# Last stage of a hybrid layer: three tiles summed on TensorE, their statistics on ScalarE, sample rows in 64-column pieces

### Which function is being tuned?

```python
hp = layer_norm(ALPHA * hp + hier_moe(hp, ...), ln2_g, ln2_b)   # 512 prompt rows
hs = layer_norm(ALPHA * hs + hier_moe(hs, ...), ln2_g, ln2_b)   # 8 sample rows
# hier_moe: y[row] = p0 * expert_a(row) + p1 * expert_b(row);  D_MODEL = 1024, LN_EPS = 1e-5
```

### What does the change do?

Tiles 2, 3 and 4 are summed by TensorE in PSUM: `h1` by the unit matrix, `G[k]` by diagonal matrices of `prob`, which VectorE makes in the expert stage. The `h1` part is issued right behind the last expert matmul, then 56 matmuls of the unit matrix by itself into bank 7, then the `G` parts as the gathers land. ScalarE takes sum, mean, squares and root of these tiles (two-pass statistics, 512 columns at a time); VectorE applies the result from PSUM. Tile 1 stays on VectorE. The 8 sample rows lie as 16 pieces of 64 columns on 128 partitions; their row sums cross partitions by a matmul with `same`. Gathers go out in the order 1, 2, samples, 3, 4, stores in the order 1, 2, 3, samples, 4. Three semaphores of earlier stages are merged into others.

```diff
+N_FINAL = 56
+        NCH = P // NSAMP
+        CHUNK = D // NCH
+        diag = cut(C1, 2, NBLK - 1, P)
+        banks_of = ((), (), (0, 1), (2, 3), (4, 5))
...
+                if b == 1:
+                    sp.dma_start(scr_p, prob[0:NSAMP, :, :].rearrange("p k t -> p (k t)")).then_inc(S["ds_out"], 16)
+                if b == 3:
+                    sp_sample_final(sp)     # hS, two rows of ln, probS: 64-column pieces on 128 partitions
...
-            for t in range(NT):
-                r, (a, b) = tile_rows(t), row_cols(t)
+            for t in range(1, NT):
+                a, b = row_cols(t)
                 for k in range(2):
-                    sp.dma_start(G[k][0:r, t, :], tokens_y[k, a:b]).then_inc(S[f"gt{t}"], 16)
+                    sp.dma_start(G[k][:, t, :], tokens_y[k, a:b]).then_inc(S[f"gt{t}"], 16)
+                if t == 2:
+                    for k in range(2):
+                        sp.dma_start(GS[k], sample_chunks(tokens_y[k, 0:NSAMP])).then_inc(S["gt0"], 16)
...
+        def pe_tokens(pe, t):
+            for n, bank in enumerate(banks_of[t]):
+                pe.matmul(pb[bank][:, :], ident, h1[:, t, 512 * n:512 * (n + 1)], start=True, stop=False)
+        def pe_final(pe):
+            def combine(t):
+                pe.wait_ge(S[f"gt{t}"], 32)
+                for n, bank in enumerate(banks_of[t]):
+                    for k in range(2):
+                        ins = pe.matmul(pb[bank][:, :], diag[:, k, t - 2, :], G[k][:, t, 512 * n:512 * (n + 1)],
+                                        start=False, stop=(k == 1))
+                    ins.then_inc(S["w_mm"], 1)
...
+            pe.wait_ge(S["fs_dv"], 1)
+            for t in range(2, NT):
+                pe_tokens(pe, t)
+            pe.wait_ge(S["y_ev"], 2 * NPAIR)
+            for _ in range(N_FINAL):
+                pe.matmul(pb[7][:, 0:P], ident, ident, start=True, stop=True)
+            combine(2)
+            over_chunks(sum_s, 2)
+            combine(3)
+            over_chunks(sq_s, 3)
+            combine(4)
...
         def act_final(act):
-            for t in range(NT):
-                act_root(act, NT + t + 1)
+            def stats(t):
+                cell = slice(2 * (t - 1), 2 * (t - 1) + 1)
+                after = slice(2 * (t - 1) + 1, 2 * (t - 1) + 2)
+                for n, bank in enumerate(banks_of[t]):
+                    act.wait_ge(S["w_mm"], NT + 2 * (t - 2) + n + 1)
+                    ins = act.activation(junk[:, n, :], pb[bank][:, :], ACT.Identity,
+                                         accum_out=part_s[:, cell if n == 0 else after])
+                act_link[0](ins)
+                act_link[0](act.activation(part_m[:, cell], part_s[:, cell], ACT.Identity, scale=-1.0 / D))
+                ins = act.activation(part_m[:, after], part_s[:, after], ACT.Identity, bias=part_m[:, cell], scale=-1.0 / D)
+                act_link[0](ins)
+                for n, bank in enumerate(banks_of[t]):
+                    ins = act.activation(junk[:, n, :], pb[bank][:, :], ACT.Square, bias=part_m[:, after],
+                                         accum_out=part_q[:, cell if n == 0 else after])
+                act_link[0](ins)
+                act_link[0](act.activation(part_v[:, cell], part_q[:, cell], ACT.Identity, bias=eps_s, scale=1.0 / D))
+                act.activation(part_v[:, after], part_q[:, after], ACT.Sqrt, bias=part_v[:, cell], scale=1.0 / D)\
+                   .then_inc(S["fv_ac"], 1)
+            act_root(act, NT + 1)
+            stats(2)
+            stats(3)
+            act.wait_ge(S["fs_dv"], 4)
+            act.activation(sd_s, var_s, ACT.Sqrt).then_inc(S["fv_ac"], 1)
+            stats(4)
...
+            def finished(t, roots):
+                after = slice(2 * (t - 1) + 1, 2 * (t - 1) + 2)
+                v.wait_ge(S["fv_ac"], roots)
+                for i, bank in enumerate(banks_of[t]):
+                    half = slice(512 * i, 512 * (i + 1))
+                    ins = v.scalar_tensor_tensor(h1[:, t, half], pb[bank][:, :], part_m[:, after], lnr[:, 3, half],
+                                                 ALU.add, ALU.mult)
+                link(ins)
+                link(v.reciprocal(part_r[:, after], part_v[:, after]))
+                v.scalar_tensor_tensor(h1[:, t, :], h1[:, t, :], part_r[:, after], lnr[:, 4, :], ALU.mult, ALU.add)\
+                 .then_inc(S["o_dv2"], 1)
...
-            gathered(0)
-            for t in range(1, NT):
-                gathered(t)
-                finished(t - 1)
-            finished(NT - 1)
+            gathered(1)
+            sample_sums()
+            norm_apply(v, h1[:, 1, :], P, NT + 1, lnr[:, 3, :], lnr[:, 4, :]).then_inc(S["o_dv2"], 1)
+            sample_squares()
+            finished(2, 1)
+            sample_variance()
+            finished(3, 2)
+            sample_finished()
+            finished(4, 4)
```

More of the change, by code:

```diff
@@ L309, in build @@
         G = [cut(RY, NT, D), cut(RYA, NT, D)]
+        NCH = P // NSAMP
+        CHUNK = D // NCH
+        hS, lnS, jS = cut(1200, CHUNK), cut(1264, 2, CHUNK), cut(1392, CHUNK)
+        probS, ones_of = cut(1456, 2, NT), cut(1466, NSAMP)
+        sum_s, mean_s, sq_s, var_s, sd_s, eps_s = (cut(1476 + 2 * i, 1) for i in range(6))
+        same = cut(1488, NSAMP, NCH)
+        GS = [cut(1616 + CHUNK * i, CHUNK) for i in range(2)]
+        diag = cut(C1, 2, NBLK - 1, P)
+        banks_of = ((), (), (0, 1), (2, 3), (4, 5))
+        part_s, part_m, part_q, part_v, part_r = (small[:, 16 + 8 * i:16 + 8 * i + 8] for i in range(5))
+        junk = cut(R1 + D, 2, 512)
         pb = [ctx.enter_context(nc.psum_tensor(f"bank{i}", [P, 512], F32)) for i in range(8)]
@@ L318, in build @@
         scr_h = nc.dram_tensor("scr_h", (2 * NTOKENS, D), F32).ap()
+        scr_p = nc.dram_tensor("scr_p", (NSAMP, 2 * NT), F32).ap()
         scr_y = nc.dram_tensor("scr_y", (2 * NTOKENS, D), F32).ap()
@@ L336, in build @@
                      "tr_mm tr_ev pre_pl cb_mm l_mm l_ac g_dv yd_mm yo_mm st_mm ht_pl h_dv ya_dv dx_pl yx_pl "
-                     "bct_mm bct_ev bcs_out ds_ac ds_out dd_in dcol_dv bcg_in0 bcg_in1 bcg_fr sh_ac sh_dv ysx_dv yst_mm yst_ev "
+                     "bct_mm bct_ev ds_ac ds_out dd_in dcol_dv bcg_in0 bcg_in1 bcg_fr sh_ac sh_dv ysx_dv yst_mm yst_ev "
                      "s_mm s_dv p_ac t_mm td_dv ta_ac pv_mm es_dv es_ac o_dv "
@@ L340, in build @@
                      "wt_in0 wt_in1 ln_in ln2_in xt_in wo_in c_mm c_ac c_dv kx_pl xr_in rms_ac mt_mm mt_ev sp_mm sp_ac w_mm lnb_dv lg_mm lg_dv rms_dv lv_dv lv_ac "
-                     "x8_ac s1_mm none_pl id_out hot_dv rt_dv rt_ac rk_mm h1_out tb_in "
+                     "none_pl id_out hot_dv rt_dv rt_ac rk_mm h1_out tb_in "
                      "xs_in0 xs_in1 xs_in2 xtr_mm xt_ev gu_mm sg_ac hid_dv "
                      "htr_mm hte_dv dn_mm y_ev ex_mm ex_ac ex_dv ex_in yw_out0 yw_out1 "
-                     "gt0 gt1 gt2 gt3 gt4 o_dv2 o_out "
+                     "gt0 gt1 gt2 gt3 gt4 fs_dv fs_mm fv_ac o_dv2 o_out "
                      "small_out kv_out out_d dve_chain act_chain").split():
@@ L420, in sp_sample_state @@
             sp.wait_ge(S["bct_ev"], 1)
-            sp.dma_start(scr_bc, bcs[0:2 * KVH * NSAMP, :]).then_inc(S["bcs_out"], 16)
-            sp.wait_ge(S["bcs_out"], 16)
+            sp.dma_start(scr_bc, bcs[0:2 * KVH * NSAMP, :]).then_inc(S["ds_out"], 16)
+            sp.wait_ge(S["ds_out"], 32)
             sp.wait_ge(S["st_mm"], 1)
@@ L439, in sp_sample_state @@
                   .then_inc(S["ds_out"], 16)
-            sp.wait_ge(S["ds_out"], 16 * (NSAMP + 1))
+            sp.wait_ge(S["ds_out"], 16 * (NSAMP + 2))
             sp.wait_ge(S["cache_in"], 16 * CACHES)
@@ L516, in extra_expert, with sample_chunks, sp_sample_final @@
             return sp.value_load(table[0:1, bass.ds(j + 1, 1)], min_val=0, max_val=NE - 1)
+        def sample_chunks(a):
+            return a.rearrange("n (c e) -> n c e", e=CHUNK)
+        def sp_sample_final(sp):
+            sp.wait_ge(S["ds_out"], 16 * (NSAMP + 3))
+            sp.wait_ge(S["h1_out"], 16 * 2 * NT)
+            sp.dma_start(hS, sample_chunks(tokens_h[0, 0:NSAMP])).then_inc(S["ln2_in"], 16)
+            for i in range(2):
+                sp.dma_start(lnS[:, i, :], io["ln"][3 + i:4 + i, :].rearrange("a (c e) -> a c e", e=CHUNK)
+                             .broadcast_to((NSAMP, NCH, CHUNK))).then_inc(S["ln2_in"], 16)
+            sp.dma_start(probS.rearrange("p k t -> p (k t)"), scr_p.unsqueeze(1).broadcast_to((NSAMP, NCH, 2 * NT))).then_inc(S["ln2_in"], 16)
         sp_extras = []
@@ L572, in sp_outputs @@
             sp.wait_ge(S["yw_out1"], all_stored)
-            for t in range(NT):
-                r, (a, b) = tile_rows(t), row_cols(t)
+            for t in range(1, NT):
+                a, b = row_cols(t)
                 for k in range(2):
-                    sp.dma_start(G[k][0:r, t, :], tokens_y[k, a:b]).then_inc(S[f"gt{t}"], 16)
-            for t in range(NT):
```

(76 more changed lines are left out.)

### What does the profiler show before the change?

The page is one execution under the profiler, slowest core; times in us unless marked ns, Lnnn a source line. Parts: engine busy times, 40 slices in busy tenths (PEclk is TensorE's granted clock), DMA queues, the critical chain, the costliest instruction groups (busy, mean ns, idle before and its releaser), DMA issues.

```text
span 924.5 us, 12871 instructions
## 1 busy us (share of the span) xinstructions
PE 804.7 (87%) x4981; PEld 572.8 (62%) x4981; DVE 473.6 (51%) x1074; ACT 271.1 (29%) x673; POOL 199.8 (22%) x173
## 2 busy tenths in 40 slices
PE   5999798999998999899999999979999888878900
PEld 5997697988896888577888644676333233323300
DVE  5999366757557756898346353480121101011168
ACT  4321444434336324968432210101101101001000
POOL 2764443434102434001000000005111101201000
PEclk9999899999997979999999999989999989998955
DMA  8330321111007112487362094457999999999252
GB/s 323 91 93 1 86 63 43 50 28 60 7 11 288 50 44 76 134 321 232 143 245 81 27 427 195 155 211 269 353 426 424 419 427 420 424 423 412 110 197 91
DMA packets 34477, 182.19 MB, mean 197 GB/s; under 512 B 10996, under 2 KB 11652, under 8 KB 23857
## 3 DMA queue, kind: packets, MB, share of 16 engines
q1 hardware_dynamic: 25488, 159.24, 44.3%
q0 software_dynamic: 7744, 17.86, 5.6%
q10 hardware_dynamic: 1184, 4.26, 1.2%
HBM read 169.03 MB, written 20.77 MB: 205 GB/s over the span
## 4 chain that ended last, share of the span: by engine, by line
PE 57%; DVE 18%; DMA 17%; issue 3%; ACT 3%; SPq 1%; POOL 0%; DVEq 0%; POOLq 0%; ACTq 0%
DMA x_f<-in_w_gu 13%; PE bank L1068 9%; PE bank L594 7%; PE bank L596 6%; PE bank L595 6%; PE bank L587 6%; DVE r_f L1546 6%; PE bank L1077 3%; PE bank L1053 2%; PE bank L778 2%; PE bank L684 2%; PE bank L810 1%; DMA o_sssm<-y_f 1%; DMA x_f<-in_conv_state 1%; PE bank L718 1%
## 5 line engine op out<-in xcount | busy, mean ns | idle before, releaser
L1068 PE MATMUL bank<-x_f,r_f 128*64 128x512 f32 x272 | 129.0, 630 | 11.4 <-DMA y_f<-in_w_gu 10.5
L594 PE MATMUL bank<-r_r,w_r 128*128 128x268 f32 x416 | 126.2, 303 | 10.7 <-DVE w_r L1523 10.1
L596 PE MATMUL bank<-r_r,w_r 128*128 128x268 f32 x416 | 122.8, 295 | 0.0
L595 PE MATMUL bank<-y_r,w_r 128*128 128x268 f32 x416 | 122.7, 295 | 0.0
L594 PEld LDWEIGHTS bank<-r_r,w_r 128*128 128x128 f32 x416 | 82.5, 198 | 15.6 <-DVE w_r L1523 10.1
L595 PEld LDWEIGHTS bank<-y_r,w_r 128*128 128x128 f32 x416 | 82.5, 198 | 0.0
L596 PEld LDWEIGHTS bank<-r_r,w_r 128*128 128x128 f32 x416 | 82.2, 198 | 0.0
L1068 PEld LDWEIGHTS bank<-x_f,r_f 128*64 128x64 f32 x272 | 38.6, 145 | 64.9 <-issue 64.9
L2051 DVE TENSOR_TENSOR y_f<-bank,y_f 128x256 f32<-128x256 f32 x17 | 7.2, 425 | 139.7 <-ACT y_f L1475 130.3
L595 PE MATMUL bank<-w_r,r_r 128*128 128x512 f32 x192 | 75.6, 394 | 0.0
L2148 POOL TENSOR_TENSOR w_r<-w_f,w_r 128x1024 fp32r<-128x1024 f32 x23 | 58.5, 2545 | 78.3 <-ACT w_r L1151 74.5
(11 more groups left out here) (379 smaller groups left out, 1601.0 us busy)
## 6 DMA issues: line engine op xcount, KB each, us to landing
x_f<-in_w_gu SPq DMA_DIRECT2D x17, 2048.0 KB, 28.3
w_f<-in_w_d SPq DMA_DIRECT2D x22, 1024.0 KB, 32.5
y_f<-in_w_gu SPq DMA_DIRECT2D x10, 2048.0 KB, 31.1
w_f<-in_w_f SPq DMA_DIRECT2D x26, 512.0 KB, 3.6
w_f<-in_w_gu SPq DMA_DIRECT2D x6, 2048.0 KB, 25.6
x_f<-in_w_d SPq DMA_DIRECT2D x11, 1024.0 KB, 33.1
w_f<-in_w_t SPq DMA_DIRECT2D x5, 2048.0 KB, 8.7
y_f<-in_state POOLq DMA_DIRECT2D x8, 512.0 KB, 5.4
```

What stands on the lines that cost most here:

```text
L594: pe.matmul(out, ah, bh, start=start, stop=False)
L595: pe.matmul(out, ah, bl, start=False, stop=False)
L596: return pe.matmul(out, al, bh, start=False, stop=stop)
L1068: ins = pe.matmul(out[half, :], XT[:, k, half], wgu[s][:, k, :], start=(k == 0), stop=(k == KC - 1))
```

### What were the times without the change?

| what | value |
|---|---|
| median of the runs | 923.37 us |
| the profiled execution's own time | 926.26 us |
| its span in the profile | 924.5 us |
| TensorE's last matmul (expert output, L1077) ends | 879.05 us |
| the last expert eviction on ScalarE ends | 879.77 us |
| the last scatter to `scr_y` is issued (GpSimd) | 880.65 us |
| the stores of tiles 1 to 4 begin (SyncE) | 904.83 us |

### What did the forecast say?

VectorE was taken to bound the last stage, then ScalarE: first pass at 893.5, last root at 906, VectorE's last 2.8 us to 909, store to 912 us of span, 12.5 us less. Predicted time 911 us, range 906 to 920.

### What happened to the run time?

New time over old: 0.9959, so close to no change.

The kernel after takes 920.21 us (median of 20 runs, 918.69 to 924.35), the kernel before 923.88 us in the same comparison (20 runs, 922.27 to 929.39). The ratio is 0.9959, 95% interval 0.9946 to 0.9972: faster by 0.4%, some 3.8 us, where 12.4 us were forecast. The profiled execution of after took 924.35 us, the slowest of its 20 runs; its span is 922.6 us against 924.5 before.

What follows compares the result with a forecast made beforehand.

Steps and rivals of the forecast that it cites:

- VectorE bounds the last stage, and the end passes to ScalarE: Last stage: VectorE ran 34.9 us without a gap; the change leaves it some 18 us, and ScalarE then sets the end.
- ScalarE needs 12.4 us for three tiles: Last stage: four passes of 512 columns and four small steps per tile, 4.1 us each, 12.4 us for three.
- TensorE's residual sums and filler end 13.5 us after the experts: Start of last stage: six residual matmuls at 0.45 us and 56 small ones at about 0.19 us end near 892.5.
- The stage ahead keeps its time, since four small loads are little beside the weights: Expert stage, ahead of the last: four more small loads were claimed to leave its time unchanged.
- The other side, a clock that falls to half under the small matmuls: Last stage: at half clock, small matmuls and residual take about 26 us, ScalarE starts near 907, total about 925 us.

### Why was the prediction wrong?

The change made the kernel faster by 0.41% (interval 0.28 to 0.54%), 920.2 us where 911 us were forecast with a range from 906. The mechanism in the last stage was right; the main cause of the small gain is that 5.2 of the 12.5 us expected there were spent on TensorE ahead of ScalarE's first pass, and about 3 of the 6.95 us that were left were lost 200 us earlier, in the stream of expert weights, by small loads for the last stage and, in the traces, by a list of rows that came late.

- **VectorE bounds the last stage, and the end passes to ScalarE: right.** VectorE's busy share fell as said, and the stage went from 49.1 to 42.15 us.
- **ScalarE needs 12.4 us for three tiles: right within 0.5 us.** From its first pass at 903.71 to its last root's end at 916.60 it took 12.9 us, 1.03 of them a wait for TensorE; the second and third tile took 3.94 us each, where 4.1 were forecast. VectorE's last part took 2.96 us against 2.8, the store 3.04 against 3.
- **TensorE's residual sums and filler end 13.5 us after the experts: the term that was mis-sized.** The forecast took the 0.45 us of one record for a residual matmul and 0.19 us, also of one record, for a small one. But a float32 matmul leaves two records. Six residual matmuls took 5.42 us instead of 2.7, 56 small ones 12.67 us instead of 10.6 (0.226 us each), and the first bank of the gathered sums another 1.9 us, so that ScalarE began 23.26 us after the start of the last expert product and not 18.1. The old page had the counter-evidence: the expert output line has 16 records for a pair, and its source has 8 matmuls. That the small ones came out so near was luck: counted by calls, the row that was used for them gives 0.38 us (24.3 us for 64 calls), too much, since its calls stand 0.33 us apart with a bf16 matmul between them, and 0.64 us apart from 300.78 to 304.62 us, in a stretch with a mean granted clock of 0.66. Two errors nearly cancelled. With 28 small matmuls in place of 56 the stage took 38.0 us and the kernel 918.6 us at a ratio of 0.9918 to before, while the gathers then set the start, 17.1 us behind the start of the last expert product: of the 6.25 us that the other 28 took, 4.15 were lost for nothing. "FP8 and Floating Point Precision" of the Trainium skill (TensorE Precision Notes) says that true float32 goes through the array in four passes. The trace agrees: two records at 0.43 us from one start to the next, 0.85 us for 512 columns at a granted clock of 1.00 (2.4 GHz), are four cycles a column.
- **The stage ahead keeps its time, since four small loads are little beside the weights: wrong.** They are about 0.1 MB beside 2 MB for one expert's gate and up weights, but what they cost is not bytes. They stand in SyncE's order ahead of 4 MB of weights, hold it for 2.76 us and consist of pieces of 256 bytes and less, in a stretch whose DMA share is about 1.00 in the kernel before. Put alone into the kernel before they made it slower by 0.20% (0.02 to 0.38%), 1.9 us. With them moved behind all weights the change's ratio went from 0.9959 to 0.9928, and moved just behind the weights of their own round, in another comparison, from 0.9978 to 0.9945; the intervals overlap a little both times. "DMA: Bandwidth & Descriptors" (Specifications) of the Trainium skill gives 512 bytes as the least transfer for line rate. The trace agrees: with the loads alone in the kernel before, the DMA engines were busy at a share of 1.02 and moved 377 GB/s instead of 429. Where GpSimd's list of the rows of each expert had landed on time, the small loads cost the weight stream 1.3 to 1.9 us. In two traces of the change the stream lost 2.9 and 4.9 us, and there the list landed about 5.5 us late: TensorE waited for rows 3.18 and 2.56 us, and in the first of them its granted clock was 0.50 from 657 to 663 us. The forecast had no term for this. No run held the list on time by itself, so how the loss divides between the two stays open.
- **The other side, a clock that falls to half under the small matmuls: did not happen.** The granted clock was 1.00 from 880 to 910 us, and with half of the small matmuls it held over a gap of 1.85 us too.

With the small loads behind all weights and 28 small matmuls the ratio to before is 0.9874 (0.9845 to 0.9903): 11.6 us of 923.9, near the 12.4 us forecast for the change as it is. That nearness is in part luck, as the residual sums still take 5.42 us there instead of 2.7, and half of the filler is gone.

### What carries over to other kernels?

Divide a group's busy time by the number of calls in the source, not by the number of records, before the mean is used as a price, and take a row whose matmuls ran back to back at the granted clock that is expected: by calls, the row used here gave 0.38 us for a small matmul, and the filler took 0.226. A load that is prefetched for a later stage is not free because it is small: look at the stretch that it is issued into, and where its DMA share is 1.00, put it behind all of the transfers that the next stage waits for. Behind one round of the weights it still cost 1.9 us of the stream, behind all of them nothing. Work that only bridges a wait should end just ahead of what it waits for; the trace shows at once when the wait has vanished behind it, as here, where the gathered sums followed the filler without a gap.

### What did the runs show of the hardware that was not expected?

A list of rows that was written by scatters landed about 5.5 us later when a 2 MB weight load was issued within 0.2 us behind the last scatter (waits of 6.86 and 7.09 us in two traces) than when 1.4 us or more lay between them (1.46 to 1.48 us in six traces). No run changed that distance alone, so that it is the cause is not shown. And four loads of at most 32 KB each, in pieces of 256 bytes and less, took 1.2 us out of a stream of weights although the DMA engines showed no idle time.
